# Hybrid encoder layer: keys and values loaded in the gate projection, gate weights cast first in slices, decay arithmetic inside the convolution

## The diff under test

The staging buffers `wst` become views of one array, the arena, that lives through the main stage. The same bytes hold `kT` and `vp`, laid out by key/value head. Once the last z weights are cast out of the staging buffers, SyncE loads keys and values there at z tiles 96, 98, 100 and 102, between its stores. The first z group is cast right after the memory weights, in four column slices, each with its own signal; the weights of the memory queries follow it. The decay arithmetic of ScalarE and VectorE moves to step 71 of the convolution part, and the store of the decay rows to z tile 15. In the main stage GpSimd asks for the first output weights after the first two chunks' decay work instead of before it. The front's small gate weight buffer becomes a view of `wbf[0]`.

```diff
-        wgf = T("wgf", [128, 8, 16], F32)
+        wgf = wbf[0][:].rearrange("p k n -> p (k n)")[:, 0:256].bitcast(F32).rearrange("p (k n) -> p k n", k=8)
...
-        groups += [(w_in_v, 3088, npre)] + [(w_in_v, 3600 + 512 * i, npreh) for i in range(4)]
-        wdst = lambda g: wm if g == 5 else wbf[g % 2]
+        groups += [(w_in_v, 3600, npreh), (w_in_v, 3088, npre)] + [(w_in_v, 3600 + 512 * i, npreh) for i in range(1, 4)]
+        ZG, ZW = (5, 7, 8, 9), (1, 0, 1, 0)
+        wdst = lambda g: wm if g == 6 else wbf[ZW[ZG.index(g)]] if g in ZG else wbf[g % 2]
+        w_done = lambda g: g + 1 + 3 * (g >= 5)
...
-        w_free = {..., 5: (b_cv, 11 * NB), 6: (m_kmm, 6), 7: (m_kmm, 4), ...}
+        w_free = {..., 5: (m_kmm, 4), 6: (b_cv, 11 * NB), 7: (m_kmm, 6), ...}
...
+            def cast_columns(g):
+                pool.wait_ge(*w_free[g])
+                pool.wait_ge(w_in_sem[g % 2], 16 * (3 - g % 2 + g // 2))
+                for cl in range(4):
+                    pool.tensor_tensor(wdst(g)[:, :, hs(cl)], wst[g % 2][:, :, hs(cl)], groups[g][2][:].to_broadcast([128, 8, 128]),
+                                       ALU.mult).then_inc(w_bf, 1)
+                load_w(g + 2)
...
-            for g in range(4, 10):
+            cast_w(4, 0, 1)
+            cast_columns(5)
+            for g in range(6, 10):
                 cast_w(g, 0, 1)
...
(SyncE, in the loop over z tiles, after the store of tile s)
+                g, part = (s - 12 * NB) // 4, (s - 12 * NB) // 2 % 2
+                if s >= 12 * NB and s % 2 == 0 and g < 2:
+                    if g == 0 and part == 0:
+                        sp.wait_ge(w_bf, w_done(9))
+                    if part == 0:
+                        sp.dma_start(out=c.kT[g], in_=c.kT_s[g]).then_inc(c.a_kv[g], 16)
+                    else:
+                        sp.dma_start(out=c.vp[g][:, :, 0:128], in_=c.v_s[:, hs(g)].rearrange("(t p) d -> p t d", p=128)).then_inc(c.a_kv[g], 16)
+                if s == GE + 3:
+                    gate_sp()
...
-            gate_sp()
             sp.wait_ge(gt_out, 64)
...
(TensorE, z tiles)
-                    if tb == 0 and cl == 0:
-                        pe.wait_ge(w_bf, g + 1)
+                    if tb == 0 and g == 0:
+                        pe.wait_ge(w_bf, 5 + cl + 1)
+                    elif tb == 0 and cl == 0:
+                        pe.wait_ge(w_bf, w_done(ZG[g]))
...
(ScalarE and VectorE, in the loop over convolution steps; their calls ahead of the z tiles go)
+                if s == NQK + 7:
+                    gate_act()
...
+                if s == NQK + 7:
+                    gate_dve()
...
(GpSimd, main stage)
-            load_wo(0)
             decay(0)
             decay_a(0)
             tail(0)
             decay(1)
             decay_a(1)
+            load_wo(0)
...
(SyncE, main stage)
-            for g in range(2):
-                sp.dma_start(out=kT[:, g], in_=c.kT_s[g]).then_inc(a_kv[g], 16)
-                if g == 0:
-                    sp.dma_start(out=qt[0][:], in_=c.qT_s[0][:, 0:768]).then_inc(a_q[0], 16)
-                sp.dma_start(out=vp[:, :, g, 0:128], in_=c.v_s[:, hs(g)].rearrange("(t p) d -> p t d", p=128)).then_inc(a_kv[g], 16)
+            sp.dma_start(out=qt[0][:], in_=c.qT_s[0][:, 0:768]).then_inc(a_q[0], 16)
...
+        KV = SL + 130 * c.NT
+        c.arena = c.tile(top, "arena", [128, max(8192, KV)], F32)
+        kv = c.arena[:].bitcast(BF16)
+        c.kT = [kv[:, g * KV:g * KV + SL] for g in range(2)]
+        c.vp = [kv[:, g * KV + SL:(g + 1) * KV].rearrange("p (t d) -> p t d", d=130) for g in range(2)]
...
-            wst = [c.tile(p12, "wst%d" % i, [128, 8, 512], F32) for i in range(2)]
+            wst = [c.arena[:, 4096 * i:4096 * (i + 1)].rearrange("p (k n) -> p k n", k=8) for i in range(2)]
```

More of the change, by code:

```diff
@@ L154, in stage_front @@
         vst = [T("vst%d" % i, [128, 256], BF16) for i in range(2)]
+        f_par, f_wg = c.sem("f_par"), c.sem("f_wg")
         S = c.front_sem
@@ L157, in stage_front @@
         n_ss, n_hb, n_tr, n_ev = S("n_ss"), S("n_hb"), S("n_tr"), [S("n_ev0"), S("n_ev1")]
-        f_par, f_wq, f_wv, f_rope = S("f_par"), S("f_wq"), S("f_wv"), [S("f_rope0"), S("f_rope1")]
-        f_wg = S("f_wg")
+        f_wq, f_wv, f_rope = S("f_wq"), S("f_wv"), [S("f_rope0"), S("f_rope1")]
         f_mm, f_val, f_sum = S("f_mm"), S("f_val"), S("f_sum")
@@ L218, in pool_program @@
         def pool_program():
-            pool.dma_start(out=wst[0][:], in_=w_in_v[:, :, 0:512]).then_inc(c.w_in_sem[0], 16)
+            pool.dma_start(out=wst[0], in_=w_in_v[:, :, 0:512]).then_inc(c.w_in_sem[0], 16)
             pool.dma_start(out=npre[:, :, 0], in_=c.npre_d).then_inc(f_par, 16)
             pool.dma_start(out=nw[:], in_=c.qkw_d).then_inc(f_par, 16)
-            pool.dma_start(out=wst[1][:], in_=w_in_v[:, :, 512:1024]).then_inc(c.w_in_sem[1], 16)
-            pool.dma_start(out=wgf[:], in_=w_in_v[:, :, 3072:3088]).then_inc(f_wg, 16)
+            pool.dma_start(out=wst[1], in_=w_in_v[:, :, 512:1024]).then_inc(c.w_in_sem[1], 16)
+            pool.dma_start(out=wgf, in_=w_in_v[:, :, 3072:3088]).then_inc(f_wg, 16)
             pool.wait_ge(f_par, 32)
@@ L235, in pool_program @@
             pool.wait_ge(f_wq, 4)
-            pool.dma_start(out=wst[0][:], in_=w_in_v[:, :, 1024:1536]).then_inc(c.w_in_sem[0], 16)
+            pool.dma_start(out=wst[0], in_=w_in_v[:, :, 1024:1536]).then_inc(c.w_in_sem[0], 16)
             pool.wait_ge(c.w_in_sem[1], 16)
@@ L243, in pool_program @@
             pool.wait_ge(f_wg, 16)
-            pool.tensor_tensor(wg[:], wgf[:], npre[:].to_broadcast([128, 8, 16]), ALU.mult).then_inc(f_wv, 1)
+            pool.tensor_tensor(wg[:], wgf, npre[:].to_broadcast([128, 8, 16]), ALU.mult).then_inc(f_wv, 1)
             pool.wait_ge(f_wq, 10)
@@ L247, in pool_program @@
             for i in range(2):
-                pool.dma_start(out=wst[i][:], in_=w_in_v[:, :, 1536 + 512 * i:2048 + 512 * i]).then_inc(c.w_in_sem[i], 16)
+                pool.dma_start(out=wst[i], in_=w_in_v[:, :, 1536 + 512 * i:2048 + 512 * i]).then_inc(c.w_in_sem[i], 16)
             def scale_v(u):
@@ L270, in pool_program @@
                 pool.wait_ge(c.w_in_sem[i], 32 + 16 * (1 - i))
-                pool.tensor_tensor(wbf[i][:], wst[i][:], npre[:].to_broadcast([128, 8, 512]), ALU.mult).then_inc(c.w_bf, 1)
+                pool.tensor_tensor(wbf[i][:], wst[i], npre[:].to_broadcast([128, 8, 512]), ALU.mult).then_inc(c.w_bf, 1)
         def pe_program():
@@ L495, in stage_proj @@
         groups = [(w_in_v, 1536 + 512 * i, npre) for i in range(3)] + [(w_mem_v, 512 * i, nmem) for i in range(2)]
-        groups += [(w_in_v, 3088, npre)] + [(w_in_v, 3600 + 512 * i, npreh) for i in range(4)]
-        wdst = lambda g: wm if g == 5 else wbf[g % 2]
+        groups += [(w_in_v, 3600, npreh), (w_in_v, 3088, npre)] + [(w_in_v, 3600 + 512 * i, npreh) for i in range(1, 4)]
+        ZG, ZW = (5, 7, 8, 9), (1, 0, 1, 0)
+        wdst = lambda g: wm if g == 6 else wbf[ZW[ZG.index(g)]] if g in ZG else wbf[g % 2]
+        w_done = lambda g: g + 1 + 3 * (g >= 5)
         NBC = 12 * NB
         NQK = 8 * NB
-        w_free = {2: (b_mm, 4 * NB), 3: (b_mm, 8 * NB), 4: (b_mm, 12 * NB), 5: (b_cv, 11 * NB), 6: (m_kmm, 6), 7: (m_kmm, 4), 8: (z_mm, 4 * NB), 9: (z_mm, 8 * NB)}
+        w_free = {2: (b_mm, 4 * NB), 3: (b_mm, 8 * NB), 4: (b_mm, 12 * NB), 5: (m_kmm, 4), 6: (b_cv, 11 * NB), 7: (m_kmm, 6), 8: (z_mm, 4 * NB), 9: (z_mm, 8 * NB)}
         b_tile = lambda s: (s // NB, s % NB)
@@ L504, in stage_proj @@
         LZ = max(ZS, MB0 + 3 * NMB) + 3
-        z_tile = lambda s: (6 + s // (4 * NB), (s // NB) % 4, s // NB, s % NB)
+        z_tile = lambda s: (s // (4 * NB), (s // NB) % 4, s // NB, s % NB)
         def m_block(s, k):
@@ L517, in load_w @@
             def load_w(g):
-                pool.wait_ge(w_bf, g - 1)
+                pool.wait_ge(w_bf, w_done(g - 2))
                 w, c0, _ = groups[g]
-                pool.dma_start(out=wst[g % 2][:], in_=w[:, :, c0:c0 + 512]).then_inc(w_in_sem[g % 2], 16)
+                pool.dma_start(out=wst[g % 2], in_=w[:, :, c0:c0 + 512]).then_inc(w_in_sem[g % 2], 16)
             def cast_w(g, part, of):
@@ L717, in pe_program @@
                     for kc in range(8):
-                        i = pe.matmul(ps[:, s % 3, :], wbf[g % 2][:, kc, hs(cl)], hT[:, kc, tb * 512:(tb + 1) * 512],
+                        i = pe.matmul(ps[:, s % 3, :], wbf[ZW[g]][:, kc, hs(cl)], hT[:, kc, tb * 512:(tb + 1) * 512],
                                       start=(kc == 0), stop=(kc == 7))
@@ L725, in pe_program @@
                         pe.wait_ge(m_q, b)
+                    else:
+                        pe.wait_ge(w_bf, w_done(6))
                     for kc in range(8):
@@ L791, in act_program @@
                 act.copy(mvp[:, kt], v4(ps[:, 6 + kt, :])).then_inc(m_kv, 1)
-            gate_act()
             for s in range(LZ):
@@ L850, in dve_program @@
```

(17 more changed lines are left out.)

## The computation

```python
h = rms_norm(x, norm_pre_w[l])
proj = h @ w_in[l]                     # 1024 -> 5648
aq, ak, av, bqkv, ba, bb, mq, z = jnp.split(proj, pts, axis=-1)
# A: 8 heads, 2 key/value heads, rotary positions, softmax attention over 4096
y_a = axial_gqa_attention(rope(rms_norm(aq)), rope(rms_norm(ak)), av)
# B: 4 heads, two directions, chunks of 64
bq, bk, bv = split(silu(centred_short_conv(bqkv, conv_w[l])))
g = -jnp.exp(a_log) * jax.nn.softplus(ba + dt_bias)     # decay
beta = jax.nn.sigmoid(bb)
y_b = rms_norm(bidir_gated_deltanet(bq, bk, bv, g, beta))
# M: 4 heads, 256 memory tokens
mk, mv = split(rms_norm(mem) @ w_mem_kv[l])
y_m = memory_cross_attention(mq, mk, mv)
mix = jnp.concatenate([y_a, y_b, y_m], axis=-1) * jax.nn.silu(z)   # z: 2048 wide
x = x + rms_norm(mix @ w_out[l], norm_post_w[l])
```

## The kernel as it stood

| | |
|---|---|
| Time, median of 3 runs | 2842.02 us (2841.59 to 2844.57) |
| Profiled execution, its own time | 2836.95 us |
| Its span, slowest core | 2835.4 us (cores 2785.4 to 2835.4) |
| PE busy | 2607.8 us, 92% of the span |
| ACT busy | 1734.2 us, 61% |
| DVE busy | 1680.6 us, 59% |
| POOL busy | 1019.1 us, 36% |
| Granted TensorE clock by core | 0.966 to 0.976 |

### One profiled run, no edit

One profiled execution on the slowest core, in us unless ns is written; L12 is line 12 of the kernel. 1 busy time (PEld: TensorE's weight loads), 2 busy tenths in 40 slices (PEclk: granted clock), 3 DMA queues, 4 the chain that ended last, 5 costly groups with the idle time before them and its releaser, 6 DMA issues. The chain is left out here.

```text
span 2835.4 us, 97405 instructions; the slowest of 8 cores (2785.4 to 2835.4 us)
## 1 busy us (share of the span) xinstructions
PE 2607.8 (92%) x36478; PEld 1729.1 (61%) x36478; DVE 1680.6 (59%) x2683; ACT 1734.2 (61%) x4052; POOL 1019.1 (36%) x960
## 2 busy tenths in 40 slices
PE   3998999979999499999999998999999999996998
PEld 2555444434444277777777777777777777773554
DVE  3895676247775156555655555666666666672544
ACT  3784899234443277677777675777777777761222
POOL 5888354040000233333434333344444444430000
PEclk9998999989999599999999999999999999997999
DMA  7663221351122622322323323232332222218983
GB/s 217 194 165 85 87 72 43 85 160 66 62 68 73 138 47 48 65 45 41 77 44 74 47 45 46 37 53 53 53 53 53 53 53 50 49 23 264 305 263 131
DMA packets 387044, 254.23 MB, mean 90 GB/s; under 512 B 256640, under 2 KB 358672, under 8 KB 386336
## 3 DMA queue, kind: packets, MB, share of 16 engines
q1 hardware_dynamic: 372608, 194.94, 29.9%
q0 software_dynamic: 13984, 53.07, 5.8%
HBM read 172.18 MB, written 75.76 MB: 87 GB/s over the span
## 5 line engine op out<-in xcount | busy, mean ns | idle before, releaser
L1506 ACT ACTIVATE sb_pT<-ps 128x384 bf16<-128x384 f32 (+1 forms) x2816 | 1135.4, 488 | 450.3 <-PE ps L1476 443.5
L1476 PE MATMUL ps<-sb_qt,sb_kT 128*128 128x384 bf16 (+1 forms) x2816 | 912.2, 326 | 50.7 <-DMA sb_vp<-v_s 27.6
L1493 PE MATMUL ps<-sb_vp,sb_pT 128*128 128x129 bf16 x8192 | 928.0, 222 | 6.3 <-issue 6.3
L1493 PEld LDWEIGHTS ps<-sb_vp,sb_pT 128*128 128x128 bf16 x8192 | 700.2, 98 | 184.4 <-issue 17.8
L1422 POOL TENSOR_TENSOR sb_Sp<-sb_St,sb_EDC 128x512 f32<-128x512 f32 x126 | 140.4, 1115 | 704.0 <-DVE sb_St L1233 704.0
L1476 PEld LDWEIGHTS ps<-sb_qt,sb_kT 128*128 128x128 bf16 x2816 | 275.4, 98 | 123.4 <-issue 65.7
L1206 DVE TENSOR_TENSOR sb_NI<-ps,sb_msk 128x256 f32<-128x256 f32 x256 | 108.5, 424 | 249.1 <-PE ps L1095 248.6
L718 PE MATMUL ps<-sb_hT,sb_wbf 128*128 128x512 bf16 x1024 | 239.2, 381 | 16.6 <-POOL sb_wbf L527 15.5
L1207 DVE COPY sb_W<-ps 128x768 f32<-128x768 f32 x256 | 242.7, 948 | 0.0
L1091 PE MATMUL ps<-sb_W 64*64 64x64 f32 x5120 | 194.8, 223 | 21.1 <-issue 19.9
L667 PE MATMUL ps<-sb_hT,sb_wbf 128*128 128x512 bf16 x768 | 183.2, 382 | 8.5 <-PEq L102 5.9
(11 more groups left out here) (213 smaller groups left out, 4201.6 us busy)
## 6 DMA issues: line engine op xcount, KB each, us to landing
sb_xt<-x SPq DMA_DIRECT2D x64, 512.0 KB, 5.3
sb_BQ<-bT_s SPq DMA_DIRECT2D x128, 192.0 KB, 6.3
sb_wst<-w_in POOLq DMA_DIRECT2D x11, 2048.0 KB, 13.9
szT_s<-sb_fst SPq DMA_DIRECT2D x128, 128.0 KB, 1.9
sb_EG<-grow_s SPq DMA_DIRECT2D x128, 128.0 KB, 4.9
sb_sz<-szT_s SPq DMA_DIRECT2D x32, 512.0 KB, 8.9
out<-sb_yt POOLq DMA_DIRECT2D x32, 512.0 KB, 7.0
bT_s<-sb_fst SPq DMA_DIRECT2D x96, 128.0 KB, 2.4
```

The lines of the kernel that those rows point to most:

```text
L1476: pe.matmul(ps[:, hh % 3, 0:w * 128], kT[:, g, n * 128:(n + 1) * 128], qt[b % 2][:, j * w * 128:(j + 1) * w * 128], start=True, stop=True) ...
L1493: i = pe.matmul(acc(j, a), pT[hh % NP][:, hs(a)], vp[:, kt, g, 0:129], start=(kt == 0 and a == 0), stop=(kt == NT - 1 and a == w - 1))
L1506: act.activation(out=pT[hh % NP][:, 0:w], in_=ps[:, hh % 3, 0:w], func=AF.Exp, scale=SCALE).then_inc(a_p, 1)
```

## Timing with the edit

Run time went down by 1.1%.

| | before | after |
|---|---|---|
| Time, median of 5 runs | 2841.59 us (2826.89 to 2844.57) | 2816.65 us (2798.35 to 3051.93) |
| Ratio of the undisturbed runs | | 0.9887, 95% interval 0.9852 to 0.9923 |
| Profiled execution, its own time | 2836.95 us | 2816.65 us |
| Span, slowest core | 2835.4 us | 2815.1 us |
| PE busy | 2607.8 us (92%) | 2613.7 us (93%) |

The kernel became faster, by 1.1%. The same kernel measured again beside a later set of runs took 2808.06 us against 2841.3 us, ratio 0.9856 (0.9791 to 0.9921).

What follows compares the result with a forecast made beforehand. TensorE was taken to bound the kernel almost throughout, so only its idle holes pay: 15.5 + 2 - 2 + 2 + 22 - 3 = 36.5 us, from 2842.0 to about 2805 us, with 2791 to 2819 us holding it 8 times in 10.

Steps and rivals of the forecast that it cites:

- The idle time before the first z matmul: Before the first z tile, TensorE's 15.5 us wait for its cast weights goes entirely, with a first column slice ready by then.
- a slow clock: At the z start, about 2 us of slow clock go along with the 15.5 us wait.
- The decay arithmetic beside the convolution: In the convolution, VectorE's four copies, 6.85 us, should be much shorter without a GpSimd cast; 2 us of TensorE stall charged.
- The start of the main stage: Main stage start: 22 us gained in all, attention and DeltaNet advancing interleaved; first DeltaNet block some 24 us earlier.
- storing the decay rows before the end of the z part: At the stage boundary, the decay rows no longer close the z part, which gives about 2 us.
- the wait for values: Before the first scores, with only queries loaded there, some 18 of the 27.6 us go.
- Loads between the z stores: In the z part, key and value loads share SyncE's queue with z stores, whose four buffers hold few tiles; 3 us charged.
- The way to a loss that the forecast named: In the z part, four loads each hold the queue 17.64 us; TensorE loses 44 us in all, giving about 2847 us.

## Review

### Why the forecast held, and which of its terms were wrong

The forecast was 2805 us, within 2791 to 2819, with faster at 0.96. Measured were 2816.65 us, near the upper end, and, in the second measurement, 2808.06 us, from about 2841.5 us.

Some words first. The z part is the stretch of the projection stage that computes the gate z; behind it the main stage begins, with attention and DeltaNet. Stretches below are means over the eight cores of a trace.

**The main cause.** TensorE was the engine at work almost all the time, and the change closed two stretches in which it stood idle.

- From the last z matmul to the first attention scores, 26.0 us became 7.5 us, since keys and values are loaded during the z part and the decay rows stored there. With the output weights still requested at once as before, it was 8.0 us. With keys and values loaded at the start of the main stage again, it was 17.0 us and the kernel's ratio to the one before was 0.9942 (0.9917 to 0.9967) instead of 0.9887 (0.9852 to 0.9923) and 0.9856 (0.9791 to 0.9921).
- From the last convolution projection to the first z matmul, 26.4 us became 11.3 us, since the first z weights are cast earlier and in slices. With GpSimd's old order of casts back it was 25.0 us, ratio 0.9962 (0.993 to 0.9995).

Together these are 33.6 us, less the 6.2 and 3.2 us by which the convolution grew, plus what the main stage gained, 0.1 us in one trace and 9.5 us in the other. The last output matmul came 28.1 us earlier in the mean of the cores in the one trace and 41.1 us in the other.

**The idle time before the first z matmul: right.** The forecast gave 15.5 us to casting the first z group in slices behind the memory weights, and 15.1 us came. It added 2 us for a slow clock, of which little came. In the kernel before (timeline, and the window 585 to 609 us with the granted clock behind the busy times):

```profile
593.39 14.10 PE L718 MATMUL ps<-sb_hT,sb_wbf 128*128 128x512 bf16 x56 [15.55 <-POOL sb_wbf L527]
...
585.00:609.00 24.00, 15.01 (x61) 6.32 (x62) 4.41 (x7) 5.46 (x8) 15.88 (x4) 0.75 0.88 221
```

The clock was there: 56 matmuls took 14.10 us at the old z start (252 ns each), behind a wait of 15.55 us and at a granted clock of 0.75, and 64 took 13.98 us at the new one (218 ns each, granted clock 1.00 from 572 to 600 us). For 56 matmuls that is 1.9 us. But TensorE's idle time inside the z part rose from 0.8 to 2.0 and 1.7 us, and the whole z part shortened only by 0.4 and 0.8 us.

**The decay arithmetic beside the convolution: mechanism incomplete, size too small.** The forecast charged 2 us, and reasoned that VectorE's four copies would be much shorter without a GpSimd cast beside them. They were: 0.94 us instead of 6.85 us. The addition behind them took 0.42 us instead of 7.77 us (8.19 us with the arithmetic ahead of the z part again). The Trainium skill's "GPSIMD Engine Reference", section "Specifications", says that GpSimd shares its SBUF interfaces with VectorE, and that a VectorE instruction contends there when it runs in a 2-port mode or has two SBUF inputs. The addition has two SBUF inputs, and its numbers agree; in which mode the copies ran no run shows. The missed step is the handshake. VectorE waits there for a value from ScalarE, ScalarE first waits until earlier stores have landed and freed its buffers, and those share the DMA engines with a 2 MB weight load asked for 3 us before. On the slowest core the stores landed after 9.2 us in the median, VectorE waited 6.09 us, and TensorE waited 5.7 us for VectorE's copy of its last projected tile. The convolution took 295.1 to 298.2 us in five traces with the arithmetic in it, 295.8 us in their mean, against 292.0 and 291.1 us without: about 4 us. With the weight load asked for 35 us later, and nothing else changed, it was 293.1 us in one trace, the stores landed after 2.3 us and VectorE waited 1.43 us; so some 2.7 of the 4 us come from that load. The Trainium skill's "DMA: Bandwidth & Descriptors", section "Queues, rings and completion order", says that a DMA engine takes turns between the queues it has work for; these landing times agree with it.

The move of this arithmetic gains little. With it ahead of the z part again, the z part took 331.2 us instead of 322.2 us and the convolution shrank to 291.1 us; the last z matmul came 2.3 and 6.0 us later than in the two traces of the changed kernel. It is not what let the z part start early: the stretch before the first z matmul stayed at 11.3 us.

**The start of the main stage: size right, reason too narrow.** The forecast gave 2 us to storing the decay rows before the end of the z part and 22 us to the start of the main stage. The stretch before the scores plus the main stage itself went from 1617.9 us to 1599.3 and 1590.4 us, so 18.6 and 27.5 us; three more kernels with this main stage unchanged give 22.7 to 30.3 us, and all five 25.0 us in the mean. The forecast put the wait for values down to the loads of keys and values. A part of it went with another request: with the 2 MB of output weights asked for later and the keys and values loaded in their old place, the stretch was 17.0 us instead of 26.0. Of these 9.0 us, 1.7 are the decay rows, stored earlier (forecast: 2); some 7.3 us remain for the output weights, by subtraction and not by a run of that edit alone. The two gains overlap and don't add, since the early keys and values give 8.0 us without the later request. That request pays elsewhere: with it undone, TensorE waited 7.7 us for DeltaNet's first block, in the mean of eight cores, instead of 1.3 and 0.8 us.

**Loads between the z stores: charged 3 us, cost next to nothing.** The new cost named was that the loads of keys and values share SyncE's queue with the stores of z. The z part took 322.2 and 321.8 us with the four loads in it and 321.6 us without them. SyncE's issues, and the window 838 to 862 us, in the kernel after:

```profile
838.02 0.39 SPq L588 DMA_DIRECT2D sb_arena<-kT_s  x1
...
844.02 0.43 SPq L590 DMA_DIRECT2D sb_arena<-v_s  x1
844.54 4.55 SPq L568 DMA_DIRECT2D mixT_s<-sb_lnv  x1
...
838.00:862.00 24.00, 24.00 (x113) 10.88 (x112) 17.18 (x15) 10.07 (x18) 0.00 (x0) 1.00 0.90 211
```

The DMA engines were busy for 0.90 of the time from 838 to 862 us, and stores issued there landed after 4.6 us in the median instead of 1.9 us, but with three tiles in 8.2 us the four buffers covered that, and TensorE was busy throughout. The way to a loss that the forecast named, each load holding SyncE's queue for 17.64 us, took that figure from the second key load of the kernel before. But the issues that were held there stood behind a load of values: that key load stood directly behind one, and the query load behind the second load of values was held for 7.58 us, while the first key load, with no load of values ahead of it, took 0.33 us. With the output weights asked for later, the issue in the place of the 17.64 us took at most 8.83 us. In the z part the four loads themselves took 0.39 to 0.43 us to issue, and the stores behind the two loads of values were held for 4.55 and 3.19 us.

**The distance to the point forecast.** With the terms as measured in the mean of two traces the sum is 15.1 (before the first z matmul) + 0.6 (z part) - 4.7 (convolution) + 18.2 (before the scores) + 4.8 (main stage) = 34.0 us, and the last output matmul came 34.6 us earlier, against 36.5 us forecast. The convolution was undercharged by 2.7 us and the loads overcharged by 3 us, and that these nearly cancelled is luck. The 4.8 us of the main stage are the least certain term, 0.1 and 9.5 us in the two traces. The medians of the first measurement lie only 25 us apart. In the execution behind the later one, the slowest core's main stage took 1617.8 us against a mean of 1591.8. The granted clock of that core was 0.94 from 1550 to 1700 us, and 0.97 to 0.99 on the others. Why it fell there is open, and it accounts for 9 us at most, 6% of the 150 us.

### What to carry to other kernels

Before crediting a wait to the transfer that ends it, list everything that the queues carry at that moment: here some 7 us of such a wait went when an unrelated 2 MB load was asked for later. The small work moved beside a busy engine cost here by its handshakes and not by its busy time; follow each wait to the engine it depends on, and ask what that engine waits for in turn, output stores included. Before pricing an issue that held a queue, look at what was issued just ahead of it. And put bulk loads where stores have several buffers of slack.

### What the runs showed of the hardware that was not expected

- The same four VectorE copies (64x256 float32) took 6.85 us beside a GpSimd cast and 0.94 us without one, and an add of 128x256 took 8.19 us beside GpSimd's casts and 0.42 us without them.
- A 128 KB store that lands after 1.9 us in quiet times took 9.2 us in the median, 12.7 us at most, while one 2 MB load was in flight on GpSimd's queue.
- The long issues around keys and values each stood behind a load of values, whatever they were themselves: a key load held SyncE's queue for 17.64 us beside the output weights and for 8.83 us with them asked for later, a query load for 7.58 us, and stores in the z part for 4.55 and 3.19 us. The loads of keys with no load of values just ahead of them took 0.32 to 0.42 us.
